# A DeepNorm decoder trunk on one core: the residual's scaling moved from VectorE to GpSimd

## The chip, the cores and the metric

The kernel runs on one core of a Trainium2 chip. The metric is the device time in microseconds (us) of that core. The engines are TensorE (PE in the profile), VectorE (DVE), ScalarE (ACT), GpSimd (POOL) and SyncE (SP, which only starts transfers here). They run their own instruction streams and meet at semaphores.

## The reference

Two layers over 256 tokens of width 2048, in float32. Layer 0 mixes with a gated linear recurrence (RG-LRU) on half of the channels and 8 heads of dilated window attention on the other half; layer 1 with 8 heads of differential attention. Each mixer is followed by a squared-ReLU MLP of width 8192. Each of the four sublayers ends in a post-norm with a scaled residual:

```python
x = layer_norm(ALPHA * x + mix, ln_mix_g[layer], ln_mix_b[layer])
x = layer_norm(ALPHA * x + squared_relu_mlp(x, mlp_w1[layer], mlp_w2[layer]), ln_mlp_g[layer], ln_mlp_b[layer])
```

`layer_norm` subtracts the mean, divides by the standard deviation and applies gain and bias per column; ALPHA is 4 to the power 1/4. The change concerns the term ALPHA * x.

## The kernel before, in words

**Weights.** All weights stream once from memory in blocks of 2048 x 512 or its like, each cut into 8 chunks of 128 x 1024. Per chunk ScalarE makes a rounded high part `w_hi` (`split_hi`, line 364), VectorE the rest `w_lo` (`split_lo`, line 981, an instruction that reads `raw` and `w_hi`, both in SBUF), and TensorE multiplies high by high, low by high and high by low (`turned_chunk`, lines 679 to 683, `natural_chunk`, lines 695 to 697). There are 4 buffers for split chunks (`NSPL`): the split of chunk k waits until TensorE has used chunk k - 4, and TensorE waits for the semaphore of `w_lo`. A turned chunk is 8 pairs of matmuls.

**The residual.** `res` holds the tokens (2 tiles of 128) in natural layout, 4096 float32 columns in each partition. Behind a layer norm it holds the normalised values *without* gain and bias. TensorE turns them, tile pair by tile pair (`turn_x`, line 735), ScalarE applies gain and bias to the turned copy (line 395) and makes its high part, VectorE its low part (`x_lo`, line 1011: reads `ln_x`, which lies in the tile `ks`, and `xT`, both in SBUF, except in the first block, where it reads PSUM). This opening block of each phase is called the lead; TensorE waits for `x_lo` of pair k before chunk k, and turns four pairs ahead.

The natural copy in `res` still has to become ALPHA * (gain * res + bias). `gain_residual` does so on VectorE, in 4 column groups of 2 x 512 columns, two instructions each (lines 1044 and 1047), after the turned tiles are made; the input's scaling is `scale_input` (line 1036), two instructions. Then each product is added (`add_natural`, line 1053, which reads PSUM and `res`).

**Order.** The order on every engine is written by hand. VectorE's residual steps stand between weight splits: chunks 14 and 15 of the even projection; positions 6, 8, 12 and 14 of the first pass of each MLP loop, which is peeled off for that; positions 13, 15, 21 and 23 of the first group of the odd projection. GpSimd loads gain and bias for each layer norm (line 343, two transfers of 1 MB) once the previous ones have been used, and otherwise computes only at the very end: for three column pieces of the last layer norm it applies gain and bias (lines 349 and 351), while VectorE does the others.

Of the kernel before, what the change touches and what calls it, by code (L numbers as in the profile page):

```python
# [143 lines left out]
def build(nc, x, positions, ev_w_in, ev_conv_w, ev_conv_b, ev_gate_a_w, ev_gate_a_b, ev_gate_x_w,  # L144
# [11 lines left out]
    with ExitStack() as ctx:  # L156
# [3 lines left out]
        def sem(name):  # L160
# [68 lines left out]
        s_scaled, s_gained = sem("input_scaled"), sem("residual_gained")  # L229
        s_bn, s_k8, s_var, s_std, s_shift = (  # L230
            sem("block_statistics"), sem("softplus_made"), sem("variance"),
# [86 lines left out]
        def _(pool):  # L318
# [17 lines left out]

            for n in range(4):
                if n == 0:
                    pool.wait_ge(s_yalo, 2)
                else:  # L340
                    pool.wait_ge(s_gained, GROUPS * n)
                for i, row in enumerate(ln_rows(n)):
                    pool.dma_start(gain_bias[:, i], row.partition_broadcast(P)[:, 0, :]).then_inc(s_gb, 16)
            pool.wait_ge(s_gb, 128)

            for n, (tok, a, b) in enumerate(FIN_POOL):
# [3 lines left out]
                pool.wait_ge(s_pool, 1 + n)  # L350
# [624 lines left out]
        def _(dve):  # L975
# [56 lines left out]
            def scale_input(half):  # L1032

                cols = res[:, half]
                dve.wait_ge(s_tr, 8)
                nc.vector.tensor_scalar(cols, cols, ALPHA, None, ALU.mult).then_inc(s_scaled, 1)

            def gain_residual(n, nb):

                cols = res[:, :, nb * CN:nb * CN + CN]  # L1040
                gain, bias = (gain_bias[:, i:i + 1, nb * CN:nb * CN + CN].to_broadcast([P, TOK, CN]) for i in range(2))
                dve.wait_ge(s_gb, 32 * (n + 1))
                dve.wait_ge(s_tr, 8 * (n + 1) + 2 * nb + 2)
                own.step(nc.vector.scalar_tensor_tensor(out=cols, in0=cols, scalar=ALPHA, in1=gain, op0=ALU.mult,
                                                        op1=ALU.mult))
                own.settle(dve)
                nc.vector.scalar_tensor_tensor(out=cols, in0=bias, scalar=ALPHA, in1=cols, op0=ALU.mult,
                                               op1=ALU.add).then_inc(s_gained, 1)

# [161 lines left out]
            def even_start(c):  # L1211
# [7 lines left out]
                if c in (14, 15):  # L1219
                    scale_input(c - 14)  # L1220
# [131 lines left out]
            def out_events(n, order, pairs, n0, base):  # L1352

                if n == 23:
                    if n0 == N_EOUT:
                        dve.wait_ge(s_scaled, TOK)
                    else:
                        dve.wait_ge(s_gained, 2 * GROUPS)
# [14 lines left out]
            def mlp(n, t0, b0, n0):  # L1373
# [20 lines left out]
                def up_down(i, last=False, first=False):  # L1394
# [18 lines left out]
                with dve.Fori(1, FB - 2) as i:  # L1413
                    up_down(i)
# [133 lines left out]
```

## Time and profile before

| quantity | value |
| --- | --- |
| median of 3 runs | 2188.2 us (2187.92 to 2188.8) |
| profiled execution, own time | 2188.2 us |
| its span, first to last instruction | 2186.4 us |
| TensorE busy | 2159.7 us, 99% |
| VectorE busy | 1432.2 us, 66% |
| ScalarE busy | 1021.9 us, 47% |
| GpSimd busy | 28.5 us, 1% |
| mean granted TensorE clock | 0.998 |

A busy share is a mean over the whole span. The span is the profiled execution's own, and 1.8 us of its time lie around it. In the rows further down, a timeline line is start, duration, engine, line of the kernel, operation, outputs <- inputs with shapes; in brackets stands how long the engine was idle before it and what released it. A line with x2 or x3 merges as many instructions.

### The profile page before, as it was taken

The numbers are of one execution on the slowest core, as the hardware profiler recorded it, in microseconds if no ns is written. First come the engines' busy times: TensorE is split into PE (matmuls) and PEld (weight loads), VectorE is DVE, ScalarE is ACT, GpSimd is POOL, SyncE is SP. The second block draws the span as 40 slices with busy tenths as digits, with TensorE's granted clock in tenths as the row PEclk, the third lists the DMA queues.
The fourth block names the chain that finished last, engine by engine and source line by source line (L and its number), as shares of the span: only waits on it lengthen the run. The fifth ranks groups of instructions, "written<-read, shape, count | busy, mean of one in ns | idle before, by whom it ended". The sixth has DMA issues, their size and how long they took to land.

```text
span 2186.4 us, 29150 instructions
## 1 busy us (share of the span) xinstructions
PE 2159.7 (99%) x11058; PEld 1836.9 (84%) x11058; DVE 1432.2 (66%) x1480; ACT 1021.9 (47%) x1224; POOL 28.5 (1%) x38
## 2 busy tenths in 40 slices
PE   8999999999999999999999999999999999999997
PEld 7888888888888888888888888888888888888886
DVE  5766666756665666566787666567656665666557
ACT  4445656444444444444645545554444444444443
POOL 2000000000000000000000000000000000000002
PEclk9999999999999999999999999999999999999999
DMA  8554564655555555555564555555655555555552
GB/s 278 174 173 165 177 236 155 231 192 184 188 195 186 186 192 192 192 173 196 169 218 158 187 168 173 176 171 187 225 187 186 195 190 192 174 194 190 192 192 96
DMA packets 203809, 409.05 MB, mean 187 GB/s; under 512 B 6800, under 2 KB 9088, under 8 KB 202736
## 3 DMA queue, kind: packets, MB, share of 16 engines
q1 hardware_dynamic: 201920, 398.94, 54.7%
q0 software_dynamic: 1840, 9.44, 1.3%
q8 instruction: 32, 0.52, 0.1%
q14 instruction: 17, 0.14, 0.0%
HBM read 406.26 MB, written 2.10 MB: 187 GB/s over the span
## 4 chain that ended last, share of the span: by engine, by line
PE 96%; DVE 1%; SPq 1%; DMA 1%; ACT 0%; issue 0%
PE ps L679 30%; PE ps L680 16%; PE ps L695 15%; PE ps L697 15%; PE ps L696 15%; PE ps L683 2%; DMA raw<-in_ev_w_in 1%; PE ps L767 0%; SPq L273 0%; PE ps L735 0%; PE ps L808 0%; SPq L275 0%; PE ps L715 0%; PE ps L713 0%; PE ps L714 0%; PE ps L766 0%
## 5 line engine op out<-in xcount | busy, mean ns | idle before, releaser
L364 ACT ACTIVATE w_hi<-raw 128x1024 fp32r<-128x1024 f32 x752 | 790.3, 1059 | 832.1 <-PE ps L697 479.1
L981 DVE TENSOR_TENSOR w_lo<-raw,w_hi 128x1024 fp32r<-128x1024 f32 x752 | 902.7, 1220 | 358.3 <-ACT w_hi L364 358.0
L679 PE MATMUL ps<-xT,w_hi 128*128 128x512 f32 x2880 | 1034.1, 401 | 4.4 <-DVE xT L1011 3.7
L680 PE MATMUL ps<-xT,w_lo 128*128 128x256 f32 x3072 | 830.5, 281 | 0.0
L679 PEld LDWEIGHTS ps<-xT,w_hi 128*128 128x128 f32 x2880 | 542.1, 188 | 130.4 <-DVE xT L1011 4.7
L680 PEld LDWEIGHTS ps<-xT,w_lo 128*128 128x128 f32 x3072 | 580.7, 189 | 17.1
L695 PE MATMUL ps<-w_hi,yT 128*128 128x512 f32 x1240 | 484.1, 390 | 0.0
L697 PE MATMUL ps<-w_hi,yT 128*128 128x512 f32 x1240 | 482.7, 389 | 0.0
L696 PE MATMUL ps<-w_lo,yT 128*128 128x512 f32 x1240 | 482.4, 389 | 0.0
L1053 DVE TENSOR_TENSOR res<-ps,res 128x1024 f32<-128x1024 f32 x131 | 160.4, 1224 | 187.6 <-PE ps L697 187.6
L697 PEld LDWEIGHTS ps<-w_hi,yT 128*128 128x128 f32 x1240 | 232.8, 188 | 48.8
L696 PEld LDWEIGHTS ps<-w_lo,yT 128*128 128x128 f32 x1240 | 232.9, 188 | 48.4
L695 PEld LDWEIGHTS ps<-w_hi,yT 128*128 128x128 f32 x1240 | 232.9, 188 | 46.9
L988 DVE TENSOR_TENSOR qs<-ps,cross 128x512 f32<-128x512 f32 x76 | 52.6, 692 | 113.6 <-ACT cross L374 89.8
L374 ACT ACTIVATE cross<-ps 128x512 f32<-128x512 f32 x48 | 28.7, 599 | 144.1 <-PE ps L683 144.1
L683 PE MATMUL ps<-xT,w_hi 128*128 128x512 f32 x192 | 76.1, 396 | 0.0
L695 PE MATMUL ps<-w_hi,xT 128*128 128x512 f32 x192 | 75.8, 395 | 0.0
L697 PE MATMUL ps<-w_hi,xT 128*128 128x512 f32 x192 | 74.8, 390 | 0.0
L696 PE MATMUL ps<-w_lo,xT 128*128 128x512 f32 x192 | 74.7, 389 | 0.0
L376 ACT ACTIVATE cross<-ps 128x512 f32<-128x512 f32 x48 | 28.7, 597 | 35.4 <-PE ps L683 35.4
L697 PEld LDWEIGHTS ps<-w_hi,xT 128*128 128x128 f32 x192 | 36.0, 188 | 7.6
L696 PEld LDWEIGHTS ps<-w_lo,xT 128*128 128x128 f32 x192 | 36.1, 188 | 7.4
(182 smaller groups left out, 897.6 us busy)
## 6 DMA issues: line engine op xcount, KB each, us to landing
raw<-in_mlp_w SPq DMA_DIRECT2D x256, 1024.0 KB, 5.0
raw<-in_od_w_in SPq DMA_DIRECT2D x48, 1024.0 KB, 5.2
raw<-in_ev_w_in SPq DMA_DIRECT2D x36, 1024.0 KB, 5.0
raw<-in_ev_w_out SPq DMA_DIRECT2D x16, 1024.0 KB, 5.0
raw<-in_od_w_out SPq DMA_DIRECT2D x16, 1024.0 KB, 5.0
raw<-in_ev_w_in SPq DMA_DIRECT2D x8, 512.0 KB, 12.9
res<-in_x SPq DMA_DIRECT2D x8, 256.0 KB, 10.5
rg<-in_ln_mix_g POOLq DMA_DIRECT2D x2, 1024.0 KB, 5.2
```

Source lines behind the costliest of these rows:

```text
L364: nc.scalar.activation(flat(w_hi[:, k % NSPL]), flat(raw[:, k % NRAW]), ACT.Copy).then_inc(s_hi, 1)
L374: nc.scalar.activation(cross[:, 0:2], ps[:, 0:2, S:2 * S], ACT.Copy).then_inc(s_cross, 1)
L376: nc.scalar.activation(cross[:, 2:4], ps[:, 2:4, S:2 * S], ACT.Copy).then_inc(s_cross, 1)
L679: nc.tensor.matmul(ps[:, f], w_hi[:, k % NSPL, i, cols], both, start=first, stop=False)
L680: ins = nc.tensor.matmul(ps[:, f, S:2 * S], w_lo[:, k % NSPL, i, cols], xT[:, rows, 0], start=False, stop=False)
L683: ins = nc.tensor.matmul(ps[:, f], w_hi[:, k % NSPL, i, cols], both, start=False, stop=True)
L695: nc.tensor.matmul(bank, src[:, kt + i, 0, toks], hi, start=(start and i == 0), stop=False)
L696: nc.tensor.matmul(bank, src[:, kt + i, 0, toks], lo, start=False, stop=False)
L697: ins = nc.tensor.matmul(bank, src[:, kt + i, 1, toks], hi, start=False, stop=(stop and i == CK - 1))
L981: nc.vector.tensor_tensor(flat(w_lo[:, k % NSPL]), flat(raw[:, k % NRAW]), flat(w_hi[:, k % NSPL]).bitcast(F32), ALU.subtract).then_inc(s_ ...
L988: nc.vector.tensor_tensor(dst[:, 2 * h:2 * h + 2], ps[:, 2 * h:2 * h + 2, 0:S], cross[:, 2 * h:2 * h + 2], ALU.add).then_inc(s_turned, 1)
L1053: nc.vector.tensor_tensor(res[:, :, nb * CN:nb * CN + CN], ps[:, pair[0]:pair[0] + 2], res[:, :, nb * CN:nb * CN + CN], ALU.add).then_inc( ...
```

## The change

GpSimd scales the input once, behind the turning of all 8 tile pairs. For each of the three inner layer norms it loads gain and bias, multiplies both by ALPHA in place, waits until all 8 tile pairs of that lead are turned, multiplies `res` by the gain and adds the bias, over all 4096 columns at once. VectorE's `scale_input` and `gain_residual` go, and with them the peeled first pass of the MLP loops; VectorE waits for one semaphore (`residual_ready`) ahead of its first addition of each phase. GpSimd's two steps of the final layer norm stay.

```diff
--- before.py
+++ after.py
@@ -226,9 +226,8 @@
         s_nact, s_ndve = sem("normalised_by_scalar"), sem("normalised_by_vector")
         s_tr, s_lnx, s_xhi, s_xlo = (sem("x_tiles_turned"), sem("ln_applied"), sem("x_hi_made"),
                                      sem("x_lo_made"))
-        s_scaled, s_gained = sem("input_scaled"), sem("residual_gained")
-        s_bn, s_k8, s_var, s_std, s_shift = (
-            sem("block_statistics"), sem("softplus_made"), sem("variance"),
+        s_res, s_bn, s_k8, s_var, s_std, s_shift = (
+            sem("residual_ready"), sem("block_statistics"), sem("softplus_made"), sem("variance"),
             sem("std"), sem("shift"))
         s_sq, s_hhi, s_hlo = sem("hidden_squared"), sem("hidden_hi"), sem("hidden_lo")
         s_S, s_neg, s_exp, s_P, s_T, s_pT, s_O = (sem("scores"), sem("neg_max"), sem("exps"), sem("probs"),
@@ -334,20 +333,32 @@
                     pool.dma_start(gates_w[64 * half:64 * half + 64, n, :, 64 * half:64 * half + 64], src).then_inc(s_gw, 16)
 
 
+            pool.wait_ge(s_tr, 8)
+            nc.gpsimd.tensor_scalar(flat(res[:]), flat(res[:]), ALPHA, None, ALU.mult).then_inc(s_res, 1)
+
             for n in range(4):
                 if n == 0:
                     pool.wait_ge(s_yalo, 2)
                 else:
-                    pool.wait_ge(s_gained, GROUPS * n)
+                    pool.wait_ge(s_res, n + 1)
                 for i, row in enumerate(ln_rows(n)):
                     pool.dma_start(gain_bias[:, i], row.partition_broadcast(P)[:, 0, :]).then_inc(s_gb, 16)
-            pool.wait_ge(s_gb, 128)
+                pool.wait_ge(s_gb, 32 * (n + 1))
+                gain, bias = (gain_bias[:, i:i + 1].to_broadcast([P, TOK, D]) for i in range(2))
+                if n < 3:
+
+                    nc.gpsimd.tensor_scalar(flat(gain_bias), flat(gain_bias), ALPHA, None, ALU.mult).then_inc(s_pool, 1)
+                    pool.wait_ge(s_pool, 2 * n + 1)
+                    pool.wait_ge(s_tr, 8 * (n + 2))
+                    nc.gpsimd.tensor_tensor(res[:], res[:], gain, ALU.mult).then_inc(s_pool, 1)
+                    pool.wait_ge(s_pool, 2 * n + 2)
+                    nc.gpsimd.tensor_tensor(res[:], res[:], bias, ALU.add).then_inc(s_res, 1)
 
             for n, (tok, a, b) in enumerate(FIN_POOL):
                 cols = res[:, tok, a:b]
                 pool.wait_ge(s_nact, 10 + n)
                 nc.gpsimd.tensor_tensor(cols, cols, gain_bias[:, 0, a:b], ALU.mult).then_inc(s_pool, 1)
-                pool.wait_ge(s_pool, 1 + n)
+                pool.wait_ge(s_pool, 7 + n)
                 nc.gpsimd.tensor_tensor(cols, cols, gain_bias[:, 1, a:b], ALU.add).then_inc(s_fin_pool, 1)
 
 
@@ -1029,24 +1040,6 @@
                     x_lo(n, j)
                 split_lo(blk, 9)
 
-            def scale_input(half):
-
-                cols = res[:, half]
-                dve.wait_ge(s_tr, 8)
-                nc.vector.tensor_scalar(cols, cols, ALPHA, None, ALU.mult).then_inc(s_scaled, 1)
-
-            def gain_residual(n, nb):
-
-                cols = res[:, :, nb * CN:nb * CN + CN]
-                gain, bias = (gain_bias[:, i:i + 1, nb * CN:nb * CN + CN].to_broadcast([P, TOK, CN]) for i in range(2))
-                dve.wait_ge(s_gb, 32 * (n + 1))
-                dve.wait_ge(s_tr, 8 * (n + 1) + 2 * nb + 2)
-                own.step(nc.vector.scalar_tensor_tensor(out=cols, in0=cols, scalar=ALPHA, in1=gain, op0=ALU.mult,
-                                                        op1=ALU.mult))
-                own.settle(dve)
-                nc.vector.scalar_tensor_tensor(out=cols, in0=bias, scalar=ALPHA, in1=cols, op0=ALU.mult,
-                                               op1=ALU.add).then_inc(s_gained, 1)
-
             def add_natural(n, nb, pair, until):
 
                 dve.wait_ge(s_used, until)
@@ -1216,8 +1209,6 @@
                     rope_turns()
                 if c == 13:
                     rope_tables()
-                if c in (14, 15):
-                    scale_input(c - 14)
                 if c == 16:
                     turned_params()
                 if c in (20, 21, 22):
@@ -1352,10 +1343,7 @@
             def out_events(n, order, pairs, n0, base):
 
                 if n == 23:
-                    if n0 == N_EOUT:
-                        dve.wait_ge(s_scaled, TOK)
-                    else:
-                        dve.wait_ge(s_gained, 2 * GROUPS)
+                    dve.wait_ge(s_res, 1 if n0 == N_EOUT else 3)
                 for m, (nb, kp, _, last) in enumerate(order):
                     if last and nb < 3 and n == m + 4:
                         add_natural(n0 + nb, nb, pairs[nb], base + m + 1)
@@ -1391,7 +1379,7 @@
                 lead(n + 1, b0)
                 squared(t0)
 
-                def up_down(i, last=False, first=False):
+                def up_down(i, last=False):
 
                     blk = i * 2 + (b0 + 1)
                     for k in range(2, 18):
@@ -1400,17 +1388,14 @@
                             hidden_lo(i)
                         if k == 9:
                             squared(i + (t0 + 1))
-                        if first and k in (6, 8, 12, 14):
-                            gain_residual(n, (6, 8, 12, 14).index(k))
+                        if k == 11:
+                            dve.wait_ge(s_res, n + 2)
                         if k == 12 and last:
                             hidden_lo(i + 1, hT_last)
                         if k in (11, 13, 15, 17):
-                            if first:
-                                dve.wait_ge(s_gained, n * GROUPS + (k - 11) // 2 + 1)
                             add_down(blk + 1, i, (k - 11) // 2)
 
-                up_down(0, first=True)
-                with dve.Fori(1, FB - 2) as i:
+                with dve.Fori(0, FB - 2) as i:
                     up_down(i)
                 up_down(FB - 2, last=True)
                 last = b0 + 2 * FB - 1
@@ -1507,8 +1492,6 @@
             for k in range(10, 26):
                 split_lo(B_OIN, k)
                 odd_blocks(k, T_OIN)
-                if k in (13, 15, 21, 23):
-                    gain_residual(1, (13, 15, 21, 23).index(k))
             n_own = own.n
             with dve.Fori(0, GROUPS - 1) as g:
                 own.loop = g * OWN_GROUP
```

GpSimd's stream from the loading of the recurrence's gate weights to its last load, before. The names are tiles: `rg` is where gain and bias lie.

```order
L334 DMA late<-in_ev_gate_x_w 64x8x64 x2
L343 DMA rg<-in_ln_mix_g 128x2048
L343 DMA rg<-in_ln_mix_b 128x2048
L343 DMA rg<-in_ln_mlp_g 128x2048
L343 DMA rg<-in_ln_mlp_b 128x2048
```

The same place in the changed kernel, with its own line numbers:

```order
L333 DMA late<-in_ev_gate_x_w 64x8x64 x2
L337 ISA
L337 TENSOR_SCALAR res<-res 128x4096
L345 DMA rg<-in_ln_mix_g 128x2048
L345 DMA rg<-in_ln_mix_b 128x2048
L350 TENSOR_SCALAR rg<-rg 128x4096
L353 TENSOR_TENSOR res<-res,rg 128x4096
L355 TENSOR_TENSOR res<-res,rg 128x4096
L345 DMA rg<-in_ln_mlp_g 128x2048
L345 DMA rg<-in_ln_mlp_b 128x2048
```

One instruction of 4096 columns scales the input; the three that follow the first loads come again, in this order, after the second and the third.

VectorE's stream at the end of the first MLP's lead and in the peeled first pass, before:

```order
L988 TENSOR_TENSOR qs<-ps,cross 128x512 x2
L1380 SCALAR_TENSOR_TENSOR qs<-qs 128x1024
L981 TENSOR_TENSOR w_lo<-raw,w_hi 128x1024 x3
L1385 TENSOR_TENSOR yT<-qs,yT 128x4x256
L981 TENSOR_TENSOR w_lo<-raw,w_hi 128x1024 x2
L1044 SCALAR_TENSOR_TENSOR res<-res,rg 128x2x512
L1047 SCALAR_TENSOR_TENSOR res<-rg,res 128x2x512
L981 TENSOR_TENSOR w_lo<-raw,w_hi 128x1024 x2
L1044 SCALAR_TENSOR_TENSOR res<-res,rg 128x2x512
L1047 SCALAR_TENSOR_TENSOR res<-rg,res 128x2x512
```

The same place in the changed kernel, where the loop now begins behind the squaring:

```order
L1368 SCALAR_TENSOR_TENSOR qs<-qs 128x1024
L1398 UNCONDITIONAL_BRANCH
L1398 ISA
L992 TENSOR_TENSOR w_lo<-raw,w_hi 128x1024
L991 REGISTER_ALU
L992 TENSOR_TENSOR w_lo<-raw,w_hi 128x1024
L991 REGISTER_ALU
L992 TENSOR_TENSOR w_lo<-raw,w_hi 128x1024
L1372 REGISTER_ALU
L1373 TENSOR_TENSOR yT<-qs,yT 128x4x256
L991 REGISTER_ALU
L992 TENSOR_TENSOR w_lo<-raw,w_hi 128x1024
```

The splits, the squaring and the hidden block's low part keep their order, and the steps on `res` between them are gone.

## Rows read from the trace of the kernel before

**Rows 1.** The page's part on busy time: engine, us (share), instructions.
```profile
PE 2159.7 (99%) x11058; PEld 1836.9 (84%) x11058; DVE 1432.2 (66%) x1480; ACT 1021.9 (47%) x1224; POOL 28.5 (1%) x38
```

**Rows 2.** The list of waits: total us, times, longest.
```profile
PE ps L679 <- DVE xT L1011: 3.7, 4, 1.0
...
PE ps L735 <- DVE res L1092: 2.6, 3, 0.9
```

**Rows 3.** Lines 1044 and 1047: count, ns min/median/max, first and last start.
```profile
L1044 DVE SCALAR_TENSOR_TENSOR res<-res,rg x12: 1206/1218/1221, 389.1 to 1521.7; 128x1024 f32<-128x1024 f32 x12
...
L1047 DVE SCALAR_TENSOR_TENSOR res<-rg,res x12: 1224/1226/1227, 390.4 to 1523.0; 128x1024 f32<-128x1024 f32 x12
```

**Rows 4.** Timeline, last 15 us, GpSimd, then VectorE: start us, us, engine.
```profile
2171.40 2.27 POOL L349 TENSOR_TENSOR res<-res,rg 128x640 f32<-128x640 f32 x1 [645.87 <-ACT res L434]
...
2175.25 1.53 POOL L349 TENSOR_TENSOR res<-res,rg 128x640 f32<-128x640 f32 x1
2176.85 2.52 POOL L351 TENSOR_TENSOR res<-res,rg 128x640 f32<-128x640 f32 x1
...
2171.25 1.02 DVE L1101 SCALAR_TENSOR_TENSOR res<-res,tiny,rg 128x768 f32<-128x768 f32 x1
2172.18 0.68 DVE L1065 TENSOR_TENSOR res<-ps,res 128x512 f32<-128x512 f32 x1
...
2175.91 0.89 DVE L1079 SCALAR_TENSOR_TENSOR tiny<-mv,tiny 128x1 f32<-128x1 f32 x1
2176.72 1.27 DVE L1098 SCALAR_TENSOR_TENSOR res<-res,mv,rg 128x1024 f32<-128x1024 f32 x1
2178.02 2.44 DVE L1101 SCALAR_TENSOR_TENSOR res<-res,tiny,rg 128x1024 f32<-128x1024 f32 x1
```

**Rows 5.** Timeline, first MLP's lead, TensorE, then VectorE.
```profile
366.21 0.60 PE L735 MATMUL ps<-cst,res 128*128 128x128 f32 x4
...
372.29 0.40 PE L679 MATMUL ps<-xT,w_hi 128*128 128x512 f32 x1
...
378.10 0.50 PE L679 MATMUL ps<-xT,w_hi 128*128 128x512 f32 x1
...
367.56 1.23 DVE L981 TENSOR_TENSOR w_lo<-raw,w_hi 128x1024 fp32r<-128x1024 f32 x1 [0.99 <-ACT w_hi L364]
369.13 0.69 DVE L1011 TENSOR_TENSOR xT<-ks,xT 128x512 fp32r<-128x512 f32 x1 [0.35 <-ACT xT L399]
...
379.47 1.23 DVE L1380 SCALAR_TENSOR_TENSOR qs<-qs 128x1024 f32<-128x1024 f32 x1
```

**Rows 6.** Timeline, first 40 us: GpSimd, VectorE, TensorE.
```profile
1.96 1.83 POOL L320 MEMSET late<- 128x2048 f32 x1
...
31.76 1.23 DVE L981 TENSOR_TENSOR w_lo<-raw,w_hi 128x1024 fp32r<-128x1024 f32 x1 [0.28 <-ACT w_hi L364]
...
35.46 2.36 DVE L981 TENSOR_TENSOR w_lo<-raw,w_hi 128x1024 fp32r<-128x1024 f32 x2 [1.53 <-ACT w_hi L364]
...
31.97 0.60 PE L735 MATMUL ps<-cst,res 128*128 128x128 f32 x4
...
38.57 0.47 PE L679 MATMUL ps<-xT,w_hi 128*128 128x512 f32 x1 [0.43 <-DVE qs L988]
```

**Rows 7.** Stretches: length, busy by engine, PEclk, DMA; last one line 679 alone.
```profile
2172.00:2174.00 2.00, 0.65 (x3) 0.19 (x1) 1.93 (x4) 0.06 (x1) 1.92 (x2) 1.00 0.42 167
2178.00:2180.00 2.00, 0.00 (x0) 0.00 (x0) 1.98 (x1) 0.00 (x0) 2.00 (x2) 0.50 0.00 0
...
9.08:12.43 3.35, 3.29 (x6) 1.80 (x6) 1.00 1.09 373
```

**Rows 8.** DMA issues on the page; chain of waits and timeline, odd projection.
```profile
rg<-in_ln_mix_g POOLq DMA_DIRECT2D x2, 1024.0 KB, 5.2
...
1096.22 0.47 PE ps L679
...
1102.55 1.21 DVE L981 TENSOR_TENSOR w_lo<-raw,w_hi 128x1024 fp32r<-128x1024 f32 x1
```

## The prediction, made before the changed kernel had run

> **What bounds the kernel now.** I read the page's busy shares first, then the list of waits, then the stretches in which instructions would move. TensorE is busy 2159.7 us of a span of 2186.4 us [rows 1], so the time is TensorE's stream and its few gaps. In the list of waits TensorE's longest waits on VectorE are 3.7 us for x tiles and 2.6 us for a layer norm's scaling [rows 2]; neither is one of the residual steps that the change removes. So nothing is won on VectorE alone, and the question is only whether the new work on GpSimd holds something up that TensorE needs.
>
> The timeline of the last 15 us answers it, since it is the only place where GpSimd computes beside VectorE [rows 4]. Read the ends of instructions. GpSimd's 640-column product is issued at 2171.40, while VectorE's scalar_tensor_tensor (two inputs in SBUF) runs until 2172.27; it ends at 2173.67, 1.40 us after that. The next undisturbed one takes 1.53 us (2175.25 to 2176.78); VectorE's one-column step, issued at 2175.91, ends at 2176.80 and lasts 0.89 us for one element. Then VectorE runs to 2177.99, GpSimd's instruction issued at 2176.85 ends at 2179.37, and VectorE's 1024-column step, issued at 2178.02, lasts 2.44 us instead of some 1.2. They take turns, whole instruction by whole instruction. VectorE's step at 2172.18, whose one tensor input is in PSUM, takes 0.68 us beside a running GpSimd instruction and isn't held. So what is held is a VectorE instruction with both inputs in SBUF. The split of weights (`split_lo`) and `x_lo` behind the first block are such instructions, and TensorE waits for both.
>
> **What goes.** 12 pairs of `gain_residual` at 1.218 and 1.226 us [rows 3] are 29.3 us of VectorE's time, and the two scalings of the input go too. They hide behind TensorE, so they are worth 0 us on the path; the bound from below is the 6.3 us of waits in rows 2. The peeled first pass of the MLP loop goes back into the loop: VectorE's order of weight splits is the same, 0 us.
>
> **What comes.** GpSimd gets 4 one-input and 6 two-input instructions of 4096 columns. For a two-input one I scale the 1.40 us of 640 columns: 2.19 ns a column, 9.0 us. The two nearest durations give 8.8 (1.37 us, 2178.00 to 2179.37) and 9.8 us (1.53 us). For a one-input one the trace shows neither a duration nor a kind: the memset of 2048 columns, 1.83 us, has no input and gives 3.7 us [rows 6]; 9.0 us is the other end. The middle, 6.3 us, is my value, as no row is nearer to one end. The Trainium skill (GPSIMD Engine Reference, Elementwise — side-by-side cycle accounting) puts a tight loop at 1.8 cycles an element at 1.2 GHz; by that the one-input instruction would be an estimated 6.1 us, and the sum 0.5 us smaller.
>
> **The three leads behind a layer norm** (the block in which x tiles are turned). GpSimd's product waits for the last of 8 tiles. In the lead of the first MLP TensorE turns it at 366.21 to 366.81 [rows 5]; with 0.2 us that I allow for the semaphore GpSimd starts at 367.0, 0.5 us before VectorE issues the split for chunk 7 (367.56). So:
> - the product holds to 376.0; the split follows, to 377.2;
> - GpSimd's sum has been waiting since 376.0, and as in rows 4 it gets its turn: 377.2 to 386.2;
> - VectorE's `x_lo` for tile pair 6 (0.69 us; before, 369.13) ends at 386.9, and TensorE's chunk 6, which began at 372.29, begins at 386.95.
>
> The delay is 2 x 9.0 - 3.3 = 14.7 us (14.3 with 8.8, 16.3 with 9.8). Chunk 7 needs `x_lo` of pair 7, two VectorE instructions later (1.2 + 0.7 us) and inside chunk 6's 2.8 us. The same order stands in the other two leads. Should GpSimd start behind the split, x_lo 6 goes between its two instructions and x_lo 7 behind both: about the same. 3 x 14.7 = 44.1 us. The stores to the residual are not late: the first `add_down` stands two blocks further on.
>
> TensorE stands still 14 us each time. At the kernel's end its last matmuls lie in 2172 to 2174, and at 2178 to 2180 the granted clock is 0.50 [rows 7], the 1.2 GHz level. At the kernel's start, after waits for its first tiles, a pair of matmuls takes 0.67 us (the window 9.08 to 12.43 begins with the first and ends with the sixth), against 0.36 us for the 16 pairs between 372.29 and 378.10: that pace costs 0.31 us a pair, 1.8 us for the six. I take 1.8 us for each lead, 5.4 in all; bounds 0 (the clock is back at once) and 3.6 each (twice the six pairs, as TensorE had turned tiles ahead of them at the kernel's start).
>
> **The start.** GpSimd's scaling waits for the 8th turned tile of x, turned at 31.97 to 32.57 [rows 6], and for VectorE's running split, to 32.99. It holds to 39.3 (6.3 us). VectorE's two splits of 35.46 to 37.82 wait for it and end at 41.7; TensorE began the next block at 38.57, 0.75 us behind them, and now at 42.4: 3.8 us (1.2 with 3.7 us, 6.5 with 9.0).
>
> **Scaling gain and bias.** The first one, in the output projection, falls among splits with a 2.7 us cadence and chunks made three ahead: 0 us. The second is late in the first MLP: GpSimd's sum ends at 386.2, the two loads (0.5 us of issue each, 5.2 us to landing [rows 8]) land at 392.6, and the scaling holds to 398.9. There VectorE squares the hidden block (379.47 + 16.5 us shift = 396.0, now 398.9), and the split behind it ends at 401.2; TensorE wants it two chunks behind 378.10 + 16.5, at 400.3: 0.9 us. The third, in the odd projection, delays a split that stood at 1102.55 by 2.7 us; it ends at 1123.0, wanted three chunks behind 1096.22 + 16.5, at 1121.2: 1.8 us. Together 2.7 us; 0 with 3.7 us each, 9.7 with 9.0.
>
> **The sum.** 3.8 + 44.1 + 5.4 + 2.7 = 56.0 us on 2188.2 us, the profiled execution's own time and also the median: 2244 us. Lowest of its terms 1.2 + 42.9 + 0 + 0 = 44, highest 6.5 + 48.9 + 10.8 + 9.7 = 76: its own range is 2232 to 2264 us.
>
> **Rivals.**
> *VectorE keeps its turn.* Behind the product VectorE has five instructions ready (split 7, x_lo 6, split 8, x_lo 7, split 9). In rows 4 each of its steps waits for the one before, which gives GpSimd its chance; here none does. If GpSimd comes in only when VectorE runs dry, chunk 6 starts at 377.95 (+5.7) and the sum then holds up squaring and split 10, wanted at 389.4 and ready at 392.4 (+3.0): 8.7 us a lead, 26 in all, with 3.8, 2.7 and about 3 for the clock: 2224 us. Against it: whoever has waited longest went next each time.
>
> *The port is given up inside a long instruction.* Rows 4 show no hold longer than 1.5 us. If 4096 columns go in pieces as long as the 640-column one, VectorE gets one two-input instruction in each 2.6 us. In the lead it needs two in 3.3 us, and runs 3 us late by the middle of the next block; with 1 us at the start that is 10 us: 2198 us. The Trainium skill (SBUF — State Buffer, Who interferes with whom) says the opposite, that the pair is held for the whole instruction and the other one fully blocks; by that the sum stays at 56 us. The trace agrees up to 640 columns; of 4096 it has no row.
>
> *All of it hidden.* The buffers are four chunks deep, 11 us of TensorE's work. If holds are shorter than the three chunks ready (8.4 us) and x_lo isn't held, the time stays at 2188 us. Against it: x_lo has both inputs in SBUF, and two holds come in a row.
>
> *Faster.* The place would be the two waits of rows 2: if VectorE, rid of 29.3 us, reaches x_lo earlier, up to 6.3 us go and the time is 2182 us. It decides only if VectorE is behind its own work at a layer norm, and there its residual steps stand after the lead, not ahead of it. Its own work hardly delays it there.
>
> *More than the bounds:* a 4096-column instruction whose gain repeats over two token tiles runs slower than in proportion, 12 us: 3 x 20.7 + 12 or so, 2262 us and upwards.
>
> **How the numbers follow.** The forecast 0.62; VectorE keeps its turn 0.12; pieces 0.13, of which a sixth ends within 0.2%; hidden 0.06; faster 0.03; above the bounds 0.04. A measurement of this kernel can tell about 0.2% (4.4 us) from no change. So slower 0.89, same 0.08, faster 0.03. The range reaches from 2198 (half of the pieces' case, all of the two above it) to 2264 us; it leaves out about 0.07 + 0.06 + 0.03 + 0.03.
>
> **What would show it.** In the changed profile GpSimd's two-input instructions last about 9 us, the second of each pair 10 because of its wait. In each lead one split and one x_lo of VectorE last 8 to 10 us. TensorE's waits on x_lo grow by some 43 us, with a granted clock of 0.50 behind them. VectorE's busy time rises although 30 us of work are gone. The forecast falls if these VectorE instructions keep their 1.2 and 0.7 us beside GpSimd's, if each is stretched a little rather than one a lot (pieces), or if four VectorE instructions pass between GpSimd's two.

## The result and the profile after

The change makes the kernel slower: 2257.76 us median of 4 runs (2256.98 to 2259.05) against 2188.06 us (4 runs), ratio 1.0321, 95% interval 1.0306 to 1.0335, so 69.7 us more. The profiled executions differ by 68.5 us in span (2254.9 against 2186.4 us).

From the page of the changed kernel: busy time, granted clock in 40 slices, the chain of waits by engine, and the group of `x_lo` (line 1022 here). This answers [rows 1].

```profile
PE 2171.2 (96%) x11058; PEld 1844.5 (82%) x11058; DVE 1476.2 (65%) x1454; ACT 1022.0 (45%) x1224; POOL 128.1 (6%) x48
...
PEclk9999998999999999999989999998999999999999
...
PE 92%; DVE 5%; issue 1%; SPq 1%; ACT 1%; DMA 1%; DVEq 0%; ACTq 0%
...
L1022 DVE TENSOR_TENSOR xT<-ks,xT 128x512 fp32r<-128x512 f32 x24 | 42.4, 1765 | 5.4 <-ACT xT L410 5.2
```

TensorE's busy share fell to 96%, three slices have a granted clock of 0.8 (none had before), and VectorE is in the chain with 5%. VectorE is busy 1476.2 us, 44 us more than before, though 32 us of work were taken from it (12 pairs of 2.44 us and two scalings of 1.21 us): an instruction that is held counts as busy. The 24 `x_lo` in the leads have a mean of 1765 ns; before, one took 692 ns. The list of waits, which answers [rows 2] (total us, times, longest):

```profile
PE ps L690 <- DVE xT L1022: 45.2, 7, 13.9
...
PE ps L690 <- DVE w_lo L992: 8.1, 3, 3.9
...
PE ps L690 <- DVE qs L999: 6.8, 1, 6.8
...
PE ps L746 <- DVE res L1085: 2.6, 3, 0.9
...
PE ps L706 <- DVE w_lo L992: 1.4, 1, 1.4
```

The waits on `x_lo` grew from 3.7 to 45.2 us, 13.9 us at a time; those on splits (8.1 and 1.4 us) are new, and the one on `qs` grew from 0.4 to 6.8 us. The wait at the layer norm is unchanged, 2.6 us. The lead of the first MLP, GpSimd, VectorE and TensorE (start, duration), which answers [rows 5]:

```profile
375.15 8.96 POOL L353 TENSOR_TENSOR res<-res,rg 128x4096 f32<-128x4096 f32 x1 [54.49 <-PE ps L746]
384.19 9.67 POOL L355 TENSOR_TENSOR res<-res,rg 128x4096 f32<-128x4096 f32 x1
...
374.04 0.69 DVE L1022 TENSOR_TENSOR xT<-ks,xT 128x512 fp32r<-128x512 f32 x1 [0.35 <-ACT xT L410]
375.74 9.46 DVE L992 TENSOR_TENSOR w_lo<-raw,w_hi 128x1024 fp32r<-128x1024 f32 x1 [1.00 <-ACT w_hi L375]
385.12 9.29 DVE L1022 TENSOR_TENSOR xT<-ks,xT 128x512 fp32r<-128x512 f32 x1
...
395.47 0.68 DVE L1022 TENSOR_TENSOR xT<-ks,xT 128x512 fp32r<-128x512 f32 x1
...
394.46 0.80 PE L690 MATMUL ps<-xT,w_hi 128*128 128x512 f32 x1 [13.93 <-DVE xT L1022]
```

The split for chunk 7, issued 0.6 us behind GpSimd's product, lasts 9.46 us; the sum, issued at 384.19, waits for that split and lasts 9.67 us; `x_lo` of pair 6 lasts 9.29 us, and TensorE goes on 0.05 us behind it. One VectorE instruction passes between the two holds. It is the turn-taking of [rows 4] with GpSimd instructions about six times as long (8.96 us against 1.53).

Windows of this stretch, one behind the start, one behind the scaling of gain and bias that follows the first lead, and one behind the scaling that follows the second (length, busy by engine in the order PE, PEld, DVE, ACT, POOL, then granted clock):

```profile
380.00:382.00 2.00, 0.54 (x4) 0.21 (x2) 2.00 (x1) 1.55 (x2) 2.00 (x1) 1.00 0.00 0
384.00:386.00 2.00, 0.00 (x0) 0.00 (x0) 2.00 (x2) 0.00 (x0) 1.92 (x2) 0.50 0.00 0
396.00:398.00 2.00, 2.00 (x8) 1.71 (x8) 1.28 (x2) 0.00 (x0) 0.00 (x0) 0.50 1.03 430
400.00:402.00 2.00, 2.00 (x13) 1.75 (x12) 0.00 (x0) 0.60 (x1) 0.47 (x1) 1.00 1.00 395
46.00:48.00 2.00, 2.00 (x8) 1.71 (x7) 1.90 (x5) 0.00 (x0) 0.00 (x0) 0.50 0.64 235
414.00:416.00 2.00, 2.00 (x8) 1.71 (x8) 2.00 (x3) 0.00 (x0) 0.00 (x0) 0.50 0.51 76
1156.00:1158.00 2.00, 1.55 (x9) 1.36 (x10) 2.00 (x3) 0.00 (x0) 0.00 (x0) 1.00 0.26 28
```

TensorE stops inside the first window; the granted clock is down to 0.50 in the second, stays there when work is back (8 instead of 13 matmul instructions in 2 us), and is 1.00 again at 400. The windows at 46 and 414 have 0.50 as well, each behind a gap of TensorE that the next rows explain; the last has 1.00, behind two gaps of 2.5 and 1.7 us. This answers [rows 7].

The one-input instructions (the scaling of the input at 31.12, of gain and bias at 401.53), with what they hold:

```profile
31.12 11.05 POOL L337 TENSOR_SCALAR res<-res 128x4096 f32<-128x4096 f32 x1 [17.51 <-PE ps L746]
...
401.53 10.55 POOL L350 TENSOR_SCALAR rg<-rg 128x4096 f32<-128x4096 f32 x1 [6.25 <-DMA rg<-in_ln_mlp_b]
...
34.28 8.38 DVE L992 TENSOR_TENSOR w_lo<-raw,w_hi 128x1024 fp32r<-128x1024 f32 x2 [1.90 <-ACT w_hi L375]
...
404.15 7.27 DVE L1368 SCALAR_TENSOR_TENSOR qs<-qs 128x1024 f32<-128x1024 f32 x1
411.35 3.48 DVE L992 TENSOR_TENSOR w_lo<-raw,w_hi 128x1024 fp32r<-128x1024 f32 x3
...
412.62 0.50 PE L690 MATMUL ps<-xT,w_hi 128*128 128x512 f32 x1 [3.92 <-DVE w_lo L992]
```

The squaring of the hidden block is issued at 404.15 and ends at 411.42; less its own 1.23 us it got through at 410.2, 8.7 us behind the start of GpSimd's instruction, which the trace shows until 412.08. So a one-input instruction of 4096 columns holds VectorE for 8.7 us, about as long as a two-input one (8.8 us, from 375.15 to the 383.97 at which the split got through), and the end shown for it is 1.9 us later than the end of the hold.

Between marks that every trace has (VectorE's first `x_lo` in each lead, and the end), the difference to before, in us, for the changed kernel and all experiments, each from its profiled execution:

| kernel | to the 1st lead | 1st to 2nd | 2nd to 3rd | to the end |
| --- | --- | --- | --- | --- |
| changed | +8.1 | +22.2 | +22.1 | +16.1 |
| no arithmetic on GpSimd | -1.1 | +0.1 | +0.8 | +0.2 |
| pieces of 512 | -1.4 | 0.0 | +6.6 | +0.2 |
| writes only | -0.7 | 0.0 | +0.3 | 0.0 |
| holds apart | +9.1 | +18.8 | +16.7 | +9.2 |
| one-input cut to 512 | -1.1 | +16.6 | +17.6 | +16.0 |
| two-input cut to 512 | +9.3 | +6.0 | +14.5 | +0.1 |
| pieces of 2048 | -0.7 | +15.6 | +22.9 | +15.1 |
| 60 matmuls in the gaps | +8.5 | +23.6 | +22.9 | +14.3 |
| 112 matmuls in the gaps | +8.5 | +24.6 | +25.6 | +25.3 |
| pieces of 1024 | -1.2 | +9.6 | +7.5 | +6.3 |
| pieces of 256 | -0.3 | 0.0 | +2.0 | +0.2 |
| pieces of 512, later | -0.4 | 0.0 | +4.4 | +0.2 |

The first column moves by some 1.5 us from execution to execution with the arrival of the first loads; in the run without arithmetic the second and fourth stay within 0.2 us of before, the third within 0.8.

### The profile page after: what moved, and what is told of

Same layout as the page of the kernel before. It is cut to its first block, busy times and chain, and to the rows that moved or that the text cites. A ratio compares the mean times of both kernels' runs of the same rounds, so it can differ in the third digit from the quotient of the medians.

```text
span 2254.9 us, 29169 instructions
## 1 busy us (share of the span) xinstructions
PE 2171.2 (96%) x11058; PEld 1844.5 (82%) x11058; DVE 1476.2 (65%) x1454; ACT 1022.0 (45%) x1224; POOL 128.1 (6%) x48
## 4 chain that ended last, share of the span: by engine, by line
PE 92%; DVE 5%; issue 1%; SPq 1%; ACT 1%; DMA 1%; DVEq 0%; ACTq 0%
PE ps L690 29%; PE ps L691 15%; PE ps L706 14%; PE ps L708 14%; PE ps L707 14%; DVE w_lo L992 2%; PE ps L694 2%; DVE xT L1022 1%; DMA raw<-in_ev_w_in 1%; PE ps L778 0%; SPq L272 0%; PE ps L819 0%; ACT w_hi L375 0%; PE ps L746 0%; SPq L274 0%
## 5 line engine op out<-in xcount | busy, mean ns | idle before, releaser
L992 DVE TENSOR_TENSOR w_lo<-raw,w_hi 128x1024 fp32r<-128x1024 f32 x752 | 945.2, 1277 | 366.0 <-ACT w_hi L375 365.6
L690 PE MATMUL ps<-xT,w_hi 128*128 128x512 f32 x2880 | 1044.2, 403 | 60.3 <-DVE xT L1022 45.2
L385 ACT ACTIVATE cross<-ps 128x512 f32<-128x512 f32 x48 | 28.8, 599 | 193.2 <-PE ps L694 193.0
L353 POOL TENSOR_TENSOR res<-res,rg 128x4096 f32<-128x4096 f32 x3 | 26.9, 8965 | 1132.1 <-PE ps L746 1132.1
L1368 DVE SCALAR_TENSOR_TENSOR qs<-qs 128x1024 f32<-128x1024 f32 x32 | 45.2, 1414 | 1.1
L1022 DVE TENSOR_TENSOR xT<-ks,xT 128x512 fp32r<-128x512 f32 x24 | 42.4, 1765 | 5.4 <-ACT xT L410 5.2
```

Source lines behind the costliest of these rows:

```text
L690: nc.tensor.matmul(ps[:, f], w_hi[:, k % NSPL, i, cols], both, start=first, stop=False)
L992: nc.vector.tensor_tensor(flat(w_lo[:, k % NSPL]), flat(raw[:, k % NRAW]), flat(w_hi[:, k % NSPL]).bitcast(F32), ALU.subtract).then_inc(s_ ...
L1022: nc.vector.tensor_tensor(xT[:, 2 * j:2 * j + 2, 1], src, hi, ALU.subtract).then_inc(s_xlo, 1)
L1368: nc.vector.scalar_tensor_tensor(out=flat(qs[:]), in0=flat(qs[:]), scalar=0.0, in1=flat(qs[:]), op0=ALU.max, op1=ALU.mult).then_inc(s_sq, 1)
```

## The experiments

The theory: all of the loss is VectorE's instructions with two SBUF inputs, held for a whole GpSimd instruction, and TensorE's clock behind the gaps. Rivals: the waits and loops that the change brought, the amount of GpSimd's work, or any GpSimd access to SBUF.

**No arithmetic on GpSimd.** Loads, waits and VectorE's shorter stream stay; the residual's scaling, gain and bias are left out.

```diff
-            nc.gpsimd.tensor_scalar(flat(res[:]), flat(res[:]), ALPHA, None, ALU.mult).then_inc(s_res, 1)
+            nc.gpsimd.memset(res[:, 0, 0:1], 0.0).then_inc(s_res, 1)
...
+                    nc.gpsimd.memset(gain_bias[:, 0, 0:1], 0.0).then_inc(s_res, 1)
```

> The changed kernel with GpSimd's 10 long instructions replaced by writes of one column each; every load, wait and semaphore stays, and all that VectorE lost stays lost. It leaves out the residual's scaling, its gain and its bias. Port theory (all of the loss is VectorE's two-input instructions held by GpSimd's long ones): back to the time before, 2188 us, within 0.2%; at best 6 us less if VectorE's lighter load frees TensorE's waits at the layer norms. Rival 'loop': the loss comes from the MLP loops without their peeled first pass or from the new waits on the residual; then the time stays 5 us or more above 2193 us.

Measured: 2187.62 us, ratio to before 1.0000 (0.9991 to 1.0010). VectorE is busy 1403.0 us there, 29 us less than before, as overlapping instructions count once. The loops, the waits and VectorE's stream cost nothing, and the work taken off VectorE brings nothing. This is also the floor of every kernel that only moves the residual's work elsewhere: none can beat the kernel before by it.

**Writes only.** Memsets of 4096 columns in place of the arithmetic, as long in total; the residual's scaling, gain and bias are left out.

```diff
-                    nc.gpsimd.tensor_tensor(res[:], res[:], gain, ALU.mult).then_inc(s_pool, 1)
...
+                        ins = nc.gpsimd.memset(flat(gain_bias), 0.0)
```

> GpSimd's long instructions replaced by memsets of 4096 columns, which write and read nothing, at the same places and about as long in total: 3 at the start (some 11 us), 3 for each scaling of gain and bias, 5 in each lead (some 18 us), each waiting for the one before. It leaves out the residual's scaling, gain and bias. If what is held is VectorE's second read from SBUF: no loss, 2188 us within 0.3%, weight splits and low parts of x at 1.2 and 0.7 us beside the memsets. If any long GpSimd instruction on SBUF holds VectorE (writes too): some 14 us a lead, 2240 us or more.

Measured: 2187.64 us, ratio 1.0004 (0.9993 to 1.0014). Its timeline, GpSimd's memsets of the start and of the first lead, then VectorE beside them:

```profile
32.27 10.70 POOL L338 MEMSET res<- 128x4096 f32 x3 [18.62 <-PE ps L753]
...
366.26 17.88 POOL L357 MEMSET rg<- 128x4096 f32 x5 [53.23 <-PE ps L753]
...
40.59 2.52 DVE L1127 CAST rg<-rg 32x256 f32<-32x256 int32 x1
...
366.89 1.23 DVE L999 TENSOR_TENSOR w_lo<-raw,w_hi 128x1024 fp32r<-128x1024 f32 x1 [0.95 <-ACT w_hi L382]
368.46 0.69 DVE L1029 TENSOR_TENSOR xT<-ks,xT 128x512 fp32r<-128x512 f32 x1 [0.35 <-ACT xT L417]
```

Split and `x_lo` keep 1.23 and 0.69 us beside five memsets of 17.9 us. So what holds them is a GpSimd instruction that reads SBUF; one that only writes does not. The cast in the third row (one input, SBUF to SBUF) took 0.27 us in the kernel before and 2.52 us here: it ends as the memsets of the start do (32.27 + 10.70 = 42.97). So this cast was held by a write, one instance only; why it was, no run shows, and it is not in TensorE's way.

**Pieces of 512 columns.**

```diff
-            nc.gpsimd.tensor_scalar(flat(res[:]), flat(res[:]), ALPHA, None, ALU.mult).then_inc(s_res, 1)
+            cut(512, TOK * D, lambda a, b: nc.gpsimd.tensor_scalar(fr[:, a:b], fr[:, a:b], ALPHA, None, ALU.mult), s_res)
...
+                    cut(512, TOK * D, lambda a, b: nc.gpsimd.tensor_tensor(fr[:, a:b], fr[:, a:b], fg[:, a % D:a % D + 512], ALU.mult))
```

`cut` issues one instruction for each piece, without waits between them; bias and the scaling of gain and bias go the same way.

> The changed kernel with each of the 10 instructions of 4096 columns cut into 8 of 512 columns, back to back without a wait between them. Same columns in total. Port theory with turns: VectorE gets in between two pieces, each of its two-input instructions is held for at most 1.3 us, and each lead loses some 3 us, the start 1 us: 2192 to 2205 us, granted clock never at 0.50 behind a lead. Rival 'amount' (the columns that GpSimd handles cost, whatever the length of an instruction): 2258 us, as with the long ones. Rival 'no turn without a wait' (GpSimd's queued pieces follow each other before VectorE gets in): also about 2258 us, and VectorE's instructions of 9 us in the leads remain.

Measured: 2194.14 us, ratio 1.0032 (1.0019 to 1.0044), as the theory had it; the amount of GpSimd's work is the same. GpSimd's product and sum (8 pieces each), VectorE beside the first, then the rotation in the odd projection, TensorE there, and the window 1108 to 1110:

```profile
365.56 14.89 POOL L365 TENSOR_TENSOR res<-res,rg 128x512 f32<-128x512 f32 x8 [49.52 <-PE ps L758]
380.52 17.80 POOL L367 TENSOR_TENSOR res<-res,rg 128x512 f32<-128x512 f32 x8
...
366.15 1.77 DVE L1004 TENSOR_TENSOR w_lo<-raw,w_hi 128x1024 fp32r<-128x1024 f32 x1 [0.94 <-ACT w_hi L387]
367.85 1.78 DVE L1034 TENSOR_TENSOR xT<-ks,xT 128x512 fp32r<-128x512 f32 x1
369.55 2.31 DVE L1004 TENSOR_TENSOR w_lo<-raw,w_hi 128x1024 fp32r<-128x1024 f32 x1
...
1099.88 2.15 DVE L1022 TENSOR_TENSOR cross<-cross,rope 32x1024 f32<-32x1024 f32 x1
...
1104.17 2.28 DVE L1004 TENSOR_TENSOR w_lo<-raw,w_hi 128x1024 fp32r<-128x1024 f32 x1
...
1106.51 0.62 PE L702 MATMUL ps<-xT,w_hi 128*128 128x512 f32 x1 [2.97 <-DVE w_lo L1004]
...
1108.00:1110.00 2.00, 2.00 (x7) 1.71 (x7) 2.00 (x2) 0.00 (x0) 2.00 (x2) 0.50 0.90 311
```

The three instructions at 366 to 372 take 1.77, 1.78 and 2.31 us in place of 1.23, 0.69 and 1.22: each waits for one piece and no more, though GpSimd's pieces are queued without a wait. What is left of the loss lies between the second and third lead, where the rotation's instructions and the split in line behind them run at half speed, until TensorE waits 2.97 us for it. The granted clock behind this wait is 0.50, so the expected clock held in the leads and not here.

**The widths between.** All ten instructions in pieces of 2048, 1024 and 256 columns, by the same code.

> All ten instructions cut into two of 2048 columns, holds of about 4.4 us. If VectorE and GpSimd take turns, each of the four instructions that VectorE needs for chunks 6 and 7 (split 7, x_lo 6, split 8, x_lo 7) waits one hold: 367.0 + 4 x 4.4 + 3.8 = 388.4 for x_lo 7, wanted at 375.1, 13.3 us a lead, nearly as much as with holds twice as long, but in two gaps of 5 to 8 us: about 3 x 15 + 8 = 53 us more than before, 2240 us (2228 to 2250). If the loss goes by the length of one hold less the cover of 8.4 us, holds of 4.4 us cost nothing: 2190 us.

> All ten instructions cut into pieces of 1024 columns, holds of 2.2 us. With turns, x_lo 7 in a lead is ready at 367.0 + 4 x 2.2 + 3.8 = 379.6, wanted at 376.2 behind a delay of 1.1: about 4.5 us a lead, no clock loss; the rotation behind the second lead loses some 8 us, the start 3: 2212 us (2204 to 2222). If only single holds longer than the cover cost: 2188 to 2192 us.

> All ten instructions cut into pieces of 256 columns, holds of some 0.6 us. With turns VectorE's two-input instruction of 1.15 us takes 1.7 to 1.8 us beside them instead of 2.3, and GpSimd's phase of work lasts longer (32 pieces at 1.8 us). The 6.6 us that pieces of 512 still lose behind the lead of the odd projection shrink to some 2: 2190 us (2187 to 2193), the ratio to before within 0.2%. If each piece has a fixed cost on the port, the loss grows again above 2194 us.

Measured: 2241.42 us for 2048 (ratio 1.0247, 1.0227 to 1.0268), 2212.09 us for 1024 (1.0112, 1.0092 to 1.0132), 2189.52 us for 256 (1.0009, 0.9999 to 1.0019). With 2194 for 512 and 2258 for 4096 that is the price by width. All three times fell where turns put them. The row of the list of waits for 2048 columns, and a window behind the second gap of the first lead, show that half as long holds make more gaps, not half the loss:

```profile
PE ps L702 <- DVE xT L1034: 35.9, 10, 5.8
...
388.00:390.00 2.00, 2.00 (x8) 1.79 (x7) 0.43 (x1) 0.00 (x0) 0.19 (x1) 0.50 0.83 254
```

Ten waits of up to 5.8 us, 35.9 us in all, against 45.2 us in seven. In a lead VectorE owes TensorE two held instructions a chunk, and each waits for one hold. The clock falls to 0.50 behind each of the two gaps of a lead. It also does so in the run with 1024 columns, where no loss by the clock was expected (0.50 from 378 to 380, behind a gap in the first lead); its third lead cost 6.3 us where about 4.5 were expected.

**Cut the one kind, leave the other whole.**

The one-input instructions cut, product and sum whole:

```diff
+            cut(512, TOK * D, lambda a, b: nc.gpsimd.tensor_scalar(fr[:, a:b], fr[:, a:b], ALPHA, None, ALU.mult), s_res)
```

Product and sum cut, the scalings whole:

```diff
+                    cut(512, TOK * D, lambda a, b: nc.gpsimd.tensor_tensor(fr[:, a:b], fr[:, a:b], fg[:, a % D:a % D + 512], ALU.mult))
```

> The changed kernel with only its 4 one-input instructions (scaling the input, scaling gain and bias) cut into pieces of 512 columns; product and sum stay whole. By the shifts read between the two traces the one-input instructions are worth 6.5 us at the start, 1.7 us in the output projection and 6.1 us twice behind the first two leads; cut up they should leave about 1 us each. Expected 2258 - 20.4 + 4 = 2241 us (2237 to 2244). If the leads alone make the loss, and one-input instructions hold nothing: 2258 us.

> The complement: product and sum cut into pieces of 512 columns, the one-input instructions whole. The three leads, 16.1 us each with their clock, should fall to some 2 us each; the one-input holds stay, 6.5 + 1.7 + 2 x 6.1 us or less, since VectorE is less behind when they come: 2207 us (2200 to 2213). With the run that cuts the others the two losses should add up to that of the whole change within 5 us. Rival: the losses don't add (one stall hides in the other), and both runs stay near 2258 or both fall near 2200.

Measured: 2237.42 us (1.0227, 1.0210 to 1.0244) and 2217.53 us (1.0133, 1.0116 to 1.0150). The first is inside what was expected. The second is 4.5 us above its range, and the two losses, 50.2 and 30.3 us, add up to 80.5 us, 10.8 more than the whole change and not within 5. The table shows where: with cut pieces the lead costs 0.1 us (last column), but the span between second and third lead costs 14.5 us. Of these 14.5 us, 6.6 are what pieces of 512 lose here by themselves (the row of that run), and the same wait behind the rotation stands in this run, 3.2 us. That leaves 7.9 us for the uncut scaling, against 22.1 - 17.6 = 4.5 us that cutting it saved. So most of the 10.8 us come from the cut pieces' own loss, which the whole change doesn't have, and the rest from the scaling's new place. There (GpSimd, VectorE, and the window 1148 to 1150):

```profile
1140.83 11.46 POOL L362 TENSOR_SCALAR rg<-rg 128x4096 f32<-128x4096 f32 x1 [7.28 <-DMA rg<-in_ln_mix_b]
...
1143.16 8.47 DVE L1022 TENSOR_TENSOR cross<-cross,rope 32x1024 f32<-32x1024 f32 x1
...
1152.70 1.20 DVE L1004 TENSOR_TENSOR w_lo<-raw,w_hi 128x1024 fp32r<-128x1024 f32 x1
...
1148.00:1150.00 2.00, 0.00 (x0) 0.00 (x0) 2.00 (x1) 0.38 (x1) 2.00 (x1) 1.00 0.00 0
```

The scaling of gain and bias has slid behind the second block, and holds not a split but the first product of k's rotation, for 7.3 us, with the second product and the split queued behind it. TensorE has nothing to do in the whole window; it waits 6.7 us and begins again at a granted clock of 0.50. In the changed kernel the scaling met the split ahead of q's rotation instead. What a hold costs depends on which VectorE instruction it meets, so terms of this kind don't add.

**Holds apart.**

```diff
                     pool.wait_ge(s_tr, 8 * (n + 2))
+                    pool.wait_ge(s_used, (B_M0, B_OIN, B_M1)[n] * BLK + 8)
...
                     pool.wait_ge(s_pool, 2 * n + 2)
+                    pool.wait_ge(s_used, (B_M0, B_OIN, B_M1)[n] * BLK + 13)
```

> The changed kernel, but in each of the three leads GpSimd's product waits until TensorE has used all 8 chunks of the lead, and its sum until 5 more chunks are used, so the two holds of 9 us don't follow each other and no low part of x is held. Each hold alone meets three chunks made ahead (8.4 us): product and sum cost about 2.7 us each, 5.5 us a phase in place of 16, and TensorE's clock stays up. 3 x 10.5 us less than the changed kernel: 2226 us, 2218 to 2234. Rival 'amount': 2258 us. If the stall came from x_lo alone, splits having enough cover: 2210 us.

Measured: 2242.73 us (ratio 1.0253, 1.0232 to 1.0273), 15 us less than the changed kernel where 31.5 were expected. VectorE and TensorE behind the first MLP's lead:

```profile
388.41 8.84 DVE L1370 SCALAR_TENSOR_TENSOR qs<-qs 128x1024 f32<-128x1024 f32 x1
397.17 3.48 DVE L994 TENSOR_TENSOR w_lo<-raw,w_hi 128x1024 fp32r<-128x1024 f32 x3
...
398.44 0.80 PE L692 MATMUL ps<-xT,w_hi 128*128 128x512 f32 x1 [5.49 <-DVE w_lo L994]
...
419.95 0.50 PE L708 MATMUL ps<-w_hi,yT 128*128 128x512 f32 x1 [1.99 <-DVE w_lo L994]
```

The product holds the squaring for 7.6 us, and three splits stand behind it in order. At this point only two chunks are made ahead, since the split behind the squaring is the one for the third; TensorE waits 5.49 us. Its next matmul lasts 0.80 us, as in the leads at the low clock. The sum costs 1.99 us. So the price of a lone hold was put at 2.7 us where the stream has three chunks ready, and here it had two; of the 9.2 us of the last column these two waits, 5.5 and 1.9 us in the third lead too, are 7.4 us, and the pairs at 0.64 us behind the first of them, at a granted clock of 0.50, are most of the rest. The direction stands: two holds in a row are dearer than two apart (16.1 against 9.2 us).

**The clock.** Matmuls of the identity ahead of TensorE's wait for chunk 6.

```diff
                 for k in range(BLK):
+                    if n > 0 and k == 6:
+                        for _ in range(60):
+                            nc.tensor.matmul(ps[:, 4, 0:P], ident, ident, start=True, stop=True)
                     pe.wait_ge(s_xlo, 8 * n + k + 1)
```

> The changed kernel with 112 small matmuls of the identity, some 12.5 us, on TensorE ahead of its wait for chunk 6 in each of the three leads, inside the 13.9 us in which it stands still. If the second part of a lead's loss is the granted clock of 0.50 behind the gap (8 pairs at 0.64 us), it goes: three times 2.1 us less than the changed kernel, 2251.5 us. If the slow pairs come from something else behind the hold: 2258 us, and 0.64 us a pair stays in the trace.

> The changed kernel with 60 matmuls of the identity on TensorE ahead of its wait for chunk 6 in each lead. Each is two of 0.107 us in the trace (the run before had 224 of them, 23.9 us, and outlasted the gap by 10 us), so 12.8 us inside the 13.9 us gap. Theory: the slow pairs behind the gap come from the granted clock; they go, three times 2.1 us: 2251.5 us. Rival: they come from the hold itself, 2258 us.

Measured: 2272.86 us (1.0397, 1.0380 to 1.0414) with 112 and 2256.76 us (1.0314, 1.0297 to 1.0332) with 60. The first tells little on the clock: each is two matmuls in the trace, and in the first lead 25.2 us of them outlasted the gap by some 11 us. The second, TensorE in the first lead (the row of x120 merges the added matmuls) and the window 396 to 398:

```profile
380.89 13.56 PE L773 MATMUL ps<-cst 128*128 128x128 f32 x120
394.95 0.51 PE L690 MATMUL ps<-xT,w_hi 128*128 128x512 f32 x1 [0.50 <-DVE xT L1025]
...
395.41 0.40 PE L690 MATMUL ps<-xT,w_hi 128*128 128x512 f32 x1
...
395.76 0.40 PE L690 MATMUL ps<-xT,w_hi 128*128 128x512 f32 x1
...
413.24 0.79 PE L690 MATMUL ps<-xT,w_hi 128*128 128x512 f32 x1 [6.45 <-DVE w_lo L995]
...
396.00:398.00 2.00, 2.00 (x13) 1.77 (x12) 1.77 (x3) 0.00 (x0) 0.00 (x0) 1.00 0.99 365
```

The time is the one that the rival named, so it is the trace that decides. Behind the added matmuls the pairs are 0.35 us apart (395.41 to 395.76) at a granted clock of 1.00, where they were 0.64 us apart at 0.50 without them, and the gap ends 33.6 us behind the lead's first `x_lo` (361.35) as it did without them (394.46 - 360.98 = 33.5), so the slow pairs were the clock. The gain shows only behind the third lead, +14.3 instead of +16.1 us. Behind the first two TensorE is 2 us further on when GpSimd's scaling holds VectorE, so it waits 6.45 us there in place of 3.92 and begins again at the low clock (0.79 us for the first matmul): what was won was lost at the next hold, and 1.4 and 0.8 us more (+23.6 and +22.9 against +22.2 and +22.1). The sum of 2251.5 us missed that.

**Pieces of 512, later.**

```diff
                     pool.wait_ge(s_tr, 8 * (n + 2))
+                    if n == 1:
+                        pool.wait_ge(s_used, (B_OIN + 2) * BLK + 2)
```

> Pieces of 512 columns, and in the odd projection GpSimd's product begins only when TensorE has used two chunks of the third block, behind VectorE's rotation of q and k instead of beside it. With pieces of 512 alone, 6.6 us were lost between the second and the third lead and 0 in the others. If they were lost because the rotation's chain of four two-input instructions, with the splits in line behind it, ran at half speed: nearly back to the time before, 2188 to 2190 us, ratio within 0.2%. If GpSimd's amount of work in the odd phase costs wherever it lies: 2194 us again.

Measured: 2191.47 us (ratio 1.0018, 1.0008 to 1.0027), between the two outcomes. Of the 6.6 us 2.2 came back; 4.4 are still lost, of which TensorE's waits for splits in natural chunks show 2.0 and one for `qs` 0.9; the rest isn't located. The delay was also not long enough: the first pieces of the product ran beside the last instruction of k's rotation (2.31 us in place of 1.21) and the six splits behind it (11.25 us). So the rotation's place was a part of the cause; whether it is all of it this run doesn't settle. That GpSimd's work could be placed entirely free was not shown; pieces of 256 come nearest.

## Why the prediction was right, and where it was short

The mechanism was the forecast's, in its order: holds for a whole instruction of 4096 columns, one VectorE instruction between two of them, the stall at chunk 6 and the clock. The time, 2257.8 us, is inside the stated range (2198 to 2264) and inside the forecast's own (2232 to 2264), but 14 us above the forecast of 2244. Between the two spans the table gives 8.1 + 22.2 + 22.1 + 16.1 = 68.5 us; the forecast's terms in the same places are 3.8 + 17.4 + 18.3 + 16.5 = 56.0.

- *The leads.* A stall of 14.7 us was forecast and 13.9 us measured; with the clock a lead, by the last column, costs 16.1 us against 16.5. The clock's share in it was somewhat larger than forecast, 16.1 - 13.9 = 2.2 us against 1.8, and the stall smaller, so the two misses partly cancel. The 1.8 us were taken from pairs at the kernel's start, where the row of [rows 7] has a granted clock of 1.00; that this slow pace was the clock's was thus assumed, and the leads bear it out (0.64 us a pair at 0.50). A two-input hold of 9.0 us was forecast and 8.8 measured.
- *The one-input hold.* This is the term that was mis-sized: 6.3 us, the middle between the memset's rate and the two-input rate, and 8.7 us measured, at the upper end of 9.0. The estimate of 6.1 us by the tight loop of the Trainium skill (GPSIMD Engine Reference, Elementwise — side-by-side cycle accounting) wasn't reached either; the measurement decides. At the start TensorE waits 6.8 us where 3.8 were forecast; the scalings behind the first and second lead cost 22.2 - 16.1 = 6.1 and 22.1 - 16.1 = 6.0 us, if every lead is put at the third one's 16.1 (by the run that cuts them, 5.6 and 4.5 us), where 0.9 and 1.8 were; the first one, forecast free, makes a wait of 1.4 us. Behind the first lead the loads also landed 0.8 us later than forecast (401.53 less the 8.1 us of shift is 393.4, against 392.6).
- *The clock behind the shorter gaps.* It was set against the leads alone. At the start 6.8 us of standing still, and behind the first lead 3.9 us, are also followed by a stretch at the low clock. Behind the second lead TensorE waits for splits twice, 2.5 and 1.7 us, and the granted clock stays at 1.00 (the window 1156 to 1158 above). So there the clock explains nothing, and some 2 us of the second scaling's 6.0 aren't located.
- *VectorE's order.* No cost for the loops and for VectorE's stream: 0 forecast, 0 measured without GpSimd's arithmetic.

The rivals: "VectorE keeps its turn" fell by the lead's timeline (one instruction between two holds) and by the cut pieces, where turns are taken without any wait between GpSimd's instructions. "The port is given up inside a long instruction" fell by the 9.46 us of one split. "All hidden" and "faster" fell; the second also by the run without arithmetic, which took the same work off VectorE and stood at 1.0000. "More than the bounds" fell: 8.8 us where 12 were supposed.

On the rule of the Trainium skill (SBUF — State Buffer, Who interferes with whom) the trace now has its row for 4096 columns: the split's 9.46 us agree with a hold for the whole instruction. That a GpSimd instruction which only writes doesn't contend with a VectorE instruction of two SBUF inputs, which the same section says, agrees with the memsets' 1.23 us.

## What to carry to other kernels

An engine that looks idle is free only as far as it shares nothing: before moving work to GpSimd, list the VectorE instructions with two SBUF inputs that TensorE waits for, and compare the length of one GpSimd instruction with the chunks that are made ahead there. If it must be GpSimd, cut the work into pieces about as long as one VectorE instruction or shorter (the same arithmetic cost 70 us in pieces of 4096 columns, 7 us at 512, and 2 us at 256, which is not clear of zero). And ask first whether the time taken off the other engine was on the path: here some 30 us of VectorE were worth 0.

## What was not expected of the hardware

- A one-input GpSimd instruction of 4096 float32 columns holds VectorE as long as a two-input one (8.7 and 8.8 us), is shown as longer (10.55 against 8.96 us), and lets go some 1.9 us before its shown end. A memset of as many columns takes 3.6 us.
- A memset on GpSimd held a VectorE cast with one SBUF input (2.52 us in place of 0.27), but no split with two.
- The two engines take turns instruction by instruction even where both queues are full.
- Keeping TensorE's clock up in a gap was worth 1.8 us behind the third lead, and nothing behind the first two, where the next hold came at a fixed time.
